# Seven half-length products in place of eight for the keys and values of the past blocks

## The chip, the cores and the metric

One Trainium2 chip, all 8 cores, each with its own query block of the same layer. The metric is the device time in microseconds of the slowest core, the median of three runs. The profile shows one execution, on core 3, the slowest of it.

## The reference

One layer of a streaming trunk: 2048 tokens, width 1024, float32. The part that matters here is the projection of the normed tokens to queries, keys and values of the attention heads (and to the recurrence's four inputs):

```python
h = rms_norm(x, attn_norm_g[l])
proj = jnp.einsum('bsd,de->bse', h, w_in[l])          # w_in: 1024 x 3584, seven groups of 512 columns
qd, kd, vd, qr, fr, ir, gr = jnp.split(proj, SPLIT_POINTS, axis=-1)
kd = rms_norm(kd.reshape(B, S, 2 * DIFF_HEADS, DIFF_HEAD_DIM), k_norm_g[l])
```

Every core needs keys and values of all 2048 tokens; attention, the gated recurrence, the output projection and a SwiGLU block follow.

## The kernel before

Three stages follow each other in one program: the projection (`project_own_and_keys`), the mixing (`mix_tokens`: attention scores against all keys, the recurrence, and the projections F and I) and the feed-forward. The tokens are cut into 8 blocks of 256, the core's own block first (block 0), then seven past blocks; a block has two tiles of 128 tokens. The weights come in groups of 512 columns: K, V, Q, RQ, GATE, F, I.

A float32 product is made of three products in the format fp32r: an operand is split into a high part (ScalarE, `split_high`, L334 for tokens, L343 for weights with the norm's gain) and the rest, a low part (VectorE, `split_low`, L420 and L426), and a unit adds high times high, high times low and low times high in one PSUM bank (`unit`, L573 to L575). A unit is one tile against one group: 8 slices of 128 rows, 24 matmuls of 512 columns. Each past block has four units, K and V for two tiles; K and V weights stay split in SBUF. Units take four PSUM banks in turn.

Pieces of 512 KB (half a block of tokens, or a quarter of a group's weights) come through a ring of raw slots on SP's queue: four slots of their own, and at the start four more that other tensors own later. The order of pieces is written out in `pieces_at`. A piece is released by VectorE after its low part, and the next load in its slot waits for that on SP (`ring_free`); stores of finished keys and values stand in the same queue, three units late (`STORE_LAG`, L261 and L269). ScalarE also squares the tokens (L326), GpSimd folds the squares (L314 to L319), TensorE sums them (`sum_squares`), and roots and reciprocals make the token norms (L350, L351, L439, L443).

Keys and queries are normed per head: ScalarE squares the unit with the token's scale (L373), VectorE reduces (L461), ScalarE takes the root (L375), VectorE the reciprocal (L464) and the product (L466); two units later TensorE transposes the tile (`turn_norm`), ScalarE makes the high part in the stage tile (`norm_high`, L360), VectorE the low part (`norm_low`, L450), and SP stores both. Before it writes a stage tile again, ScalarE waits for the store of the block before it. Values are scaled by ScalarE (L384) and stored.

All engines run their instructions in the order written: for each unit first the split of the pieces put there, then roots, then the stage copy of the unit two before, then what finishes the unit.

## Time and profile before

| what | value |
|---|---|
| median of 3 runs | 748.7 us (748.49 to 748.7) |
| the profiled execution | 748.75 us, span of its slowest core 747.0 us |
| TensorE matmul busy | 723.2 us (97%), 4388 matmuls |
| VectorE busy | 396.4 us (53%) |
| ScalarE busy | 350.7 us (47%) |
| GpSimd busy | 102.8 us (14%) |
| DMA | 116.21 MB, mean 156 GB/s |

Busy time is the time in which an instruction of that engine runs. Matmuls overlap, so TensorE's busy time says when it has work and not how fast it is; the distance from one matmul's start to the next one's says that. Idle time of an engine that is not the bottleneck costs nothing. The granted clock in the stretches is TensorE's.

### The profile page before, as it was taken

How to read it: one execution, taken by the hardware profiler on the slowest of the kernel's cores; microseconds unless marked ns; L12 is line 12 of the kernel's file. 1: busy time of each engine (PE TensorE's matmuls, PEld its weight loads, DVE VectorE, ACT ScalarE, POOL GpSimd, SP SyncE). 2: the span in 40 equal slices, each digit the busy share in tenths (PEclk: the TensorE clock that was granted, in tenths of full speed). 3: DMA queues.
4: the chain of work that ended last, by engine and by line, in shares of the span. 5: the costliest groups of instructions: out<-in, count | busy, mean ns of one | idle time of the engine just before them, and what ended most of it. 6: DMA issues, size and time to landing. Idle time of an engine off the chain costs nothing. (4 is left out here: it accounts for less than half of the span.)

```text
span 747.0 us, 11125 instructions; the slowest of 8 cores (738.4 to 747.0 us)
## 1 busy us (share of the span) xinstructions
PE 723.2 (97%) x4388; PEld 622.5 (83%) x4388; DVE 396.4 (53%) x613; ACT 350.7 (47%) x479; POOL 102.8 (14%) x94
## 2 busy tenths in 40 slices
PE   4998999999999999999999999999999999999998
PEld 3886898888888888888898989898888888888886
DVE  4663736374254345273837272634785655576541
ACT  5644645554424355262626263535756533356330
POOL 3200220232301970010302020000100000000000
PEclk9999999999999999999999999999999999999999
DMA  8465467555096838352735364364785566774901
GB/s 253 141 171 147 141 157 209 113 170 142 12 230 183 227 110 223 74 156 71 185 76 152 90 165 122 104 184 127 233 265 137 179 193 177 201 201 140 301 4 56
DMA packets 67731, 116.21 MB, mean 156 GB/s; under 512 B 5056, under 2 KB 32960, under 8 KB 67680
## 3 DMA queue, kind: packets, MB, share of 16 engines
q1 hardware_dynamic: 67632, 115.37, 56.0%
q8 instruction: 35, 0.57, 0.3%
q14 instruction: 16, 0.13, 0.1%
q0 software_dynamic: 48, 0.13, 0.1%
HBM read 99.76 MB, written 15.73 MB: 155 GB/s over the span
## 5 line engine op out<-in xcount | busy, mean ns | idle before, releaser
L1652 DVE TENSOR_TENSOR ff_w_lo<-ff_raw,ff_w_hi 128x1024 fp32r<-128x1024 f32 x74 | 87.8, 1231 | 23.3 <-ACT ff_w_hi L1553 22.8
L1553 ACT ACTIVATE ff_w_hi<-ff_raw 128x1024 fp32r<-128x1024 f32 x74 | 73.4, 1053 | 21.9 <-PE ff_prod L1853 21.2
L1887 PE MATMUL ff_prod<-ff_w_hi,ff_h_hi 128*128 128x512 f32 (+1 forms) x192 | 71.9, 374 | 0.0
L1889 PE MATMUL ff_prod<-ff_w_hi,ff_h_lo 128*128 128x512 f32 (+1 forms) x192 | 71.4, 372 | 0.0
L1888 PE MATMUL ff_prod<-ff_w_lo,ff_h_hi 128*128 128x512 f32 (+1 forms) x192 | 71.3, 371 | 0.0
L1099 DVE CUSTOM_DVE_ANT_0 mix_expo<-mix_scores,mix_past_mask 128x512 f32<-128x512 f32 x48 | 33.1, 691 | 71.5 <-PE mix_scores L1245 71.5
L993 ACT ACTIVATE mix_wt<-mix_turned 128x512 f32<-128x512 f32 x32 | 19.2, 599 | 59.8 <-PE mix_turned L1272 59.4
L1889 PEld LDWEIGHTS ff_prod<-ff_w_hi,ff_h_lo 128*128 128x128 f32 x192 | 36.2, 188 | 6.3
L1888 PEld LDWEIGHTS ff_prod<-ff_w_lo,ff_h_hi 128*128 128x128 f32 x192 | 36.2, 188 | 6.2
L1887 PEld LDWEIGHTS ff_prod<-ff_w_hi,ff_h_hi 128*128 128x128 f32 x192 | 36.2, 188 | 6.1
L1099 DVE CUSTOM_DVE_ANT_0 mix_expo<-mix_scores,mix_own_mask 128x512 f32<-128x512 f32 x16 | 11.1, 692 | 51.5 <-PE mix_scores L1245 51.5
L1220 PE MATMUL mix_prod<-in_x_hi_past,in_w_b_hi 128*128 128x256 f32 x128 | 37.9, 296 | 0.0
L1220 PE MATMUL mix_prod<-in_x_hi_own,in_w_b_hi 128*128 128x256 f32 x128 | 37.6, 294 | 0.0
L1221 PE MATMUL mix_prod<-in_x_lo_own,in_w_b_hi 128*128 128x256 f32 x128 | 36.1, 282 | 0.0
L1221 PE MATMUL mix_prod<-in_x_lo_past,in_w_b_hi 128*128 128x256 f32 x128 | 36.1, 282 | 0.0
L1222 PE MATMUL mix_prod<-in_x_hi_past,in_w_b_lo 128*128 128x256 f32 x128 | 36.1, 282 | 0.0
L1222 PE MATMUL mix_prod<-in_x_hi_own,in_w_b_lo 128*128 128x256 f32 x128 | 36.1, 282 | 0.0
L1851 PE MATMUL ff_prod<-ff_w_hi,ff_f_hi 128*128 128x512 f32 x88 | 34.3, 390 | 0.0
L1853 PE MATMUL ff_prod<-ff_w_hi,ff_f_lo 128*128 128x512 f32 x88 | 34.2, 389 | 0.0
L1852 PE MATMUL ff_prod<-ff_w_lo,ff_f_hi 128*128 128x512 f32 x88 | 34.2, 389 | 0.0
L982 ACT ACTIVATE mix_expo<-mix_expo,all_neg_max 128x2048 f32<-128x2048 f32 x16 | 32.1, 2004 | 3.9 <-DVE all_neg_max L1108 3.8
L314 POOL TENSOR_TENSOR all_attended<-all_attended 128x512 f32<-128x512 f32 x8 | 12.6, 1576 | 154.2 <-ACT all_attended L326 154.2
(289 smaller groups left out, 1937.7 us busy)
## 6 DMA issues: line engine op xcount, KB each, us to landing
mix_keys<-keys SPq DMA_DIRECT2D x64, 256.0 KB, 4.7
proj_raw<-in_w_in SPq DMA_DIRECT2D x26, 512.0 KB, 7.7
ff_raw<-in_w_gate SPq DMA_DIRECT2D x22, 512.0 KB, 6.5
ff_raw<-in_w_up SPq DMA_DIRECT2D x22, 512.0 KB, 5.3
ff_raw<-in_w_down SPq DMA_DIRECT2D x22, 512.0 KB, 7.3
mix_v<-values SPq DMA_DIRECT2D x30, 256.0 KB, 4.2
proj_raw<-in_x_t SPq DMA_DIRECT2D x13, 512.0 KB, 7.7
keys<-proj_stage_hi SPq DMA_DIRECT2D x16, 256.0 KB, 4.1
```

The lines of the kernel that those rows point to most:

```text
L1099: nc.vector.tensor_tensor_reduce(out=expo[:, m, n * BANK:(n + 1) * BANK], in0=scores[k % 2][:], in1=mask, scale=1.0, scalar=2 * MASKED, op ...
L1220: pe.matmul(dst, wh[:, c, feat], xh[:, c, :], start=c == 0, stop=False)
L1221: pe.matmul(dst, wh[:, c, feat], xl[:, c, :], start=False, stop=False)
L1222: last = pe.matmul(dst, wl[:, c, feat], xh[:, c, :], start=False, stop=c == KS - 1)
L1553: nc.scalar.activation(w_hi[i % SPLITS][:], raw[i % RING][:], ACT.Copy).then_inc(hi_made, 1)
L1652: nc.vector.tensor_tensor(w_lo[i % SPLITS][:], raw[i % RING][:], w_hi[i % SPLITS][:].bitcast(F32), ALU.subtract).then_inc(lo_made, 1)
L1851: pe.matmul(out[:], hi[:, k, tok], wh[:, cols], start=first, stop=False)
L1852: pe.matmul(out[:], hi[:, k, tok], wl[:, cols], start=False, stop=False)
L1853: last = pe.matmul(out[:], lo[:, k, tok], wh[:, cols], start=False, stop=final)
L1887: pe.matmul(out, h_hi[:, k + m, tok], wh[:, m, :], start=k + m == 0, stop=False)
L1888: pe.matmul(out, h_hi[:, k + m, tok], wl[:, m, :], start=False, stop=False)
L1889: last = pe.matmul(out, h_lo[:, k + m, tok], wh[:, m, :], start=False, stop=k + m == KS - 1)
```

## The change

The own block comes first and whole: K, Q, V, RQ and GATE for block 0, ten units called jobs 0 to 9. Then each of the seven past blocks is made as a 2 x 2 product of matrices: its two token tiles against the two halves of the 1024 rows (a11, a12; a21, a22), times the halves of K and V (b11 and b21 of K, b12 and b22 of V). A form of Strassen's scheme needs seven products of half length in place of eight, 12 matmuls each, in the order p1, p6, p2, p7, p5, p4, p3. Four of them take sums of token parts, made by GpSimd (`combine_x`), and four take sums of weight parts, made once by all three other engines: "pair" works load the matching parts of K and V a second time, in four works for the operands of p7 and p6 and in four more for those of p5 and p4. Each work loads two pieces of 512 KB. All seven token operands of a block are split by themselves (`a_high`, `a_low`), 512 wide, six jobs ahead, and `p2` adds to the bank of `p1`, `p7` and `p4` to that of `p6`, `p3` to that of `p5`, so VectorE must have read the bank in between (`add_product`), and ScalarE keeps a copy of p1.

Squares are taken in quarters through one buffer, so that ScalarE waits for GpSimd's fold of the one before. The ring's slots are given out by a small planner: the slot that was released first among those still usable. Four slots may be used longest (0 to 3), slot 4 until job 3, slot 6 until job 5, slot 5 until job 7, slot 7 until job 29. The result for the pieces around the first past block, by its rule: x(1) stays in slots 3 and 0 from job 6 to job 13; the eight pieces of the second pass go through slots 1, 2 and 7, the second half of each of its pairs in the slot of a half that the pair before releases. On SP the store of a job stands behind the loads put at the jobs before it. The mixing stage takes its first scores in another order (the last bank of keys at the end, for both maps), finishes the last norm itself, lays its tiles out in another order and loads keys earlier; the feed-forward issues four loads before a wait in place of after it. F, I and the own tokens are loaded near the end (the tokens a second time, "again").

The core of the diff:

```diff
-    units = [(g, b, i) for g in (K, V) for b in range(2) for i in range(TT)] + [(Q, 0, i) for i in range(2)]
-    for b in range(2, BLOCKS - 2):
-        units += [(g, b, i) for g in (K, V) for i in range(TT)]
-        units += [({2: RQ, 3: GATE}[b], 0, i) for i in range(2)] if b in (2, 3) else []
-
-    units += [(g, b, i) for g in (K, V) for b in range(BLOCKS - 2, BLOCKS) for i in range(TT)]
-    N = len(units)
...
+    PRODUCTS = ("p1", "p6", "p2", "p7", "p5", "p4", "p3")
+    NP = len(PRODUCTS)
+    jobs = [(g, 0, i) for g in (K, Q, V, RQ, GATE) for i in range(2)]
+    OWN = len(jobs)
+    jobs += [(p, b, 0) for b in range(1, BLOCKS) for p in PRODUCTS]
+    N = len(jobs)
...
+    def bank_of(n):
+        p, b, i = jobs[n]
+        if n < OWN:
+            return n % 5
+        return BANK_A[(b - 1) % 3] if p in ("p1", "p2") else BANK_B if p in ("p5", "p3") else BANK_C
...
+    works_at = {n: [] for n in range(-1, N + 1)}
+    works_at[-1] = [("own", 0), ("w", K, 0), ("w", K, 1), ("own", 1), ("w", K, 2), ("w", K, 3)]
+    works_at[0] = [("w", Q, q) for q in range(4)]
+    works_at[2] = [("w", V, 0), ("w", V, 1)]
+    works_at[3] = [("w", V, 2), ("w", V, 3)]
+    works_at[4] = [("w", RQ, 0), ("w", RQ, 1)]
+    works_at[5] = [("w", RQ, 2), ("w", RQ, 3)]
+    works_at[6] = [("pair", 1, 0), ("w", GATE, 0), ("pair", 1, 1), ("w", GATE, 1), ("w", GATE, 2), ("a", 1, 0)]
+    works_at[8] = [("w", GATE, 3), ("pair", 1, 2), ("a", 1, 1), ("pair", 1, 3), ("a", 1, 2)]
+    works_at[10] = [("a", 1, 3), ("pair", 2, 0), ("pair", 2, 1)]
+    works_at[11] = [("a", 1, 4), ("pair", 2, 2)]
+    works_at[12] = [("pair", 2, 3), ("a", 1, 5)]
+    works_at[13] = [("a", 1, 6)]
+    for n in range(job(2, 0), N):
+        works_at[max(n - 6, 14)].append(("a", 1 + (n - OWN) // NP, (n - OWN) % NP))
+    last = BLOCKS - 1
+    works_at[job(last, 2)] += [("w", G_F, 0), ("w", G_F, 1)]
+    works_at[job(last, 3)] += [("w", G_F, 2), ("w", G_F, 3)]
+    works_at[job(last, 4)] += [("again", 0), ("again", 1)]
+    works_at[job(last, 5)] += [("w", G_I, 0)]
+    works_at[job(last, 6)] += [("w", G_I, 1), ("w", G_I, 2)]
+    works_at[N] += [("w", G_I, 3)]
+    works = [w for n in range(-1, N + 1) for w in works_at[n]]
...
+    usable_until = {RING: 3, RING + 1: 7, RING + 2: 5, RING + 3: job(BLOCKS // 2 - 1, "p3") - 1}
...
+        taken = min(free, key=lambda r: gone[r])
+        if slots[taken]:
+            step = max(step, released_at[slots[taken][-1]] - 1)
+        slots[taken].append(piece)
+        loads_at[step].append(piece)
...
+    SUMMED_AFTER = {9: 1, **{job(b, "p4"): b + 1 for b in range(1, BLOCKS - 1)}}
+    ROOTS_AT = {0: 0, 10: 1, **{job(b, "p3"): b + 1 for b in range(1, BLOCKS - 1)}}
...
+            for n in range(-1, N + STORE_LAG):
+                if STORE_LAG <= n < job(BLOCKS - 1, "p5") + STORE_LAG:
+                    store(n - STORE_LAG)
+                for piece in loads_at[n] if n <= N else ():
                     load(piece)
...
+            def fold(b, j):
+                k = 4 * b + j
+                pool.wait_ge(sq_made, k + 1)
+                if j == 0:
+                    if b:
+                        pool.wait_ge(sums_done, b)
+                    nc.gpsimd.tensor_tensor(folded_sq[:], sq[:, 0:TB], sq[:, TB:2 * TB], ALU.add).then_inc(folded, 1)
+                    return
+                nc.gpsimd.tensor_tensor(sq[:, 0:TB], sq[:, 0:TB], sq[:, TB:2 * TB], ALU.add).then_inc(fold_half, 1)
+                pool.wait_ge(fold_half, 3 * b + j)
+                pool.wait_ge(folded, k)
+                nc.gpsimd.tensor_tensor(folded_sq[:], folded_sq[:], sq[:, 0:TB], ALU.add).then_inc(folded, 1)
+            def combine_x(b, step):
+                a11, a12, a21, a22 = (x_part(b, t, h) for t in range(2) for h in range(2))
+                count = 4 * (b - 1) + step
+                if count:
+                    pool.wait_ge(combined_x, count)
+                if step == 0:
+                    for k in range(2):
+                        wait_landed(pool, ("x", b, k))
+                    if b > 1:
+                        pool.wait_ge(a_lo, a_index(b - 1, PRODUCTS.index("p5")) + 1)
+                    out = nc.gpsimd.tensor_tensor(s1_work, a21, a22, ALU.add)
+                elif step == 1:
+                    pool.wait_ge(sq_made, 4 * b + 2)
+                    out = nc.gpsimd.tensor_tensor(a21, a11, a21, ALU.subtract)
+                elif step == 2:
+                    pool.wait_ge(a_lo, a_index(b, 0) + 1)
+                    out = nc.gpsimd.tensor_tensor(a11, s1_work, a11, ALU.subtract)
+                else:
+                    pool.wait_ge(a_lo, a_index(b, PRODUCTS.index("p2")) + 1)
+                    pool.wait_ge(sq_made, 4 * b + 4)
+                    out = nc.gpsimd.tensor_tensor(a12, a12, a11, ALU.subtract)
+                out.then_inc(combined_x, 1)
...
+            def square(b, j):
+                k = 4 * b + j
+                if k:
+                    act.wait_ge(folded, k)
+                part = raw_of(("x", b, j // 2))[:, 2 * (j % 2):2 * (j % 2) + 2, :]
+                nc.scalar.activation(sq.rearrange("p (k n) -> p k n", n=TB), part, ACT.Square).then_inc(sq_made, 1)
...
+            def a_high(work):
+                _, b, pos = work
+                k = a_index(b, pos)
+                if pos == 0:
+                    for half in range(2):
+                        wait_landed(act, ("x", b, half))
+                if b > 1:
+                    act.wait_ge(unit_done, job(b - 1, pos) + 1)
+                elif pos >= 3:
+                    act.wait_ge(unit_done, OWN)
+                if PRODUCTS[pos] in ("p5", "p7", "p6", "p3"):
+                    act.wait_ge(combined_x, 4 * (b - 1) + {"p5": 1, "p7": 2, "p6": 3, "p3": 4}[PRODUCTS[pos]])
+                if pos == 0:
+                    square(b, 0)
+                nc.scalar.activation(a_place(pos)[0], a_source(b, pos), ACT.Copy).then_inc(a_hi, 1)
+                if pos < 3:
+                    square(b, pos + 1)
...
+            def pair_high(work):
+                k = pairs.index(work)
+                b11, b12, b21, b22 = pair_parts(work)
+                g0, g1 = g_col[:, work[2]:work[2] + 1], g_col[:, HALF + work[2]:HALF + work[2] + 1]
+                for half in range(2):
+                    wait_landed(act, work + (half,))
+                if work[1] == 1:
+                    nc.scalar.activation(b22, b22, ACT.Copy, scale=g1)
+                    nc.scalar.activation(b12, b12, ACT.Copy, scale=g0).then_inc(pair_scaled, 1)
+                    act.wait_ge(unit_done, 6)
+                else:
+                    nc.scalar.activation(b11, b11, ACT.Copy, scale=g0).then_inc(pair_scaled, 1)
+                    act.wait_ge(unit_done, OWN)
+                for n, (src, (hi, lo)) in enumerate(zip((b12, b11) if work[1] == 1 else (b12, b21), pair_targets(work))):
+                    if work[1] == 1:
+                        act.wait_ge(*((pair_sub, k + 1) if n == 0 else (pair_sum, k + 1)))
+                    else:
+                        act.wait_ge(pair_sum, PASS + 3 * (k - PASS) + (1, 3)[n])
+                    nc.scalar.activation(hi, src, ACT.Copy).then_inc(pair_hi, 1)
...
+                    dve.wait_ge(pair_scaled, k + 1)
+                    count = PASS + 3 * (k - PASS)
+                    nc.vector.scalar_tensor_tensor(out=b12, in0=b12, scalar=g0, in1=b11, op0=ALU.mult, op1=ALU.subtract).then_inc(pair_sum, 1)
+                    dve.wait_ge(pair_sum, count + 1)
+                    nc.vector.scalar_tensor_tensor(out=b22, in0=b22, scalar=g1, in1=b12, op0=ALU.mult, op1=ALU.subtract).then_inc(pair_sum, 1)
+                    dve.wait_ge(pair_sum, count + 2)
+                    nc.vector.scalar_tensor_tensor(out=b21, in0=b21, scalar=g1, in1=b22, op0=ALU.mult, op1=ALU.subtract).then_inc(pair_sum, 1)
+                for n, (src, (hi, lo)) in enumerate(zip((b12, b11) if work[1] == 1 else (b12, b21), pair_targets(work))):
+                    dve.wait_ge(pair_hi, 2 * k + n + 1)
+                    last = nc.vector.tensor_tensor(lo, src, hi.bitcast(F32), ALU.subtract)
+                last.then_inc(pair_lo, 1)
+                dve.wait_ge(pair_lo, k + 1)
+                for half in range(2):
+                    release(dve, work + (half,))
...
+            def add_product(n, out, kept):
+                p, b, _ = jobs[n]
+                nc.vector.tensor_tensor(out, prod[bank_of(n)][:], kept, ALU.add).then_inc(added, 1)
+                dve.wait_ge(added, sum_of(b, p))
+                dve.sem_inc(prod_free[bank_of(n)], 1)
...
+                if p == "p6":
+                    add_product(n, with_p6, first_sum)
+                elif p == "p7":
+                    if b == 1:
+                        dve.wait_ge(gate_stored, 16 * CH)
+                    add_product(n, with_p7, first_sum)
+                elif p in ("p5", "p3"):
+                    v = value_jobs.index(n)
+                    dve.wait_ge(v_stored[v % 2], 16 * (v // 2))
+                    dve.wait_ge(added, sum_of(b, "p7" if p == "p5" else "p6"))
+                    add_product(n, v_stage[v % 2], with_p7 if p == "p5" else with_p6)
+                elif p == "p4":
+                    add_product(n, second_keys, first_sum)
...
+            def product(n):
+                p, b, _ = jobs[n]
+                pos = PRODUCTS.index(p)
+                wait_bank(n)
+                pe.wait_ge(a_lo, a_index(b, pos) + 1)
+                if b == 1:
+                    pe.wait_ge(lo_made, plain.index(("w", V, 3)) + 1)
+                    if p in ("p6", "p7"):
+                        pe.wait_ge(pair_lo, HALF)
+                    elif p in ("p5", "p4"):
+                        pe.wait_ge(pair_lo, 2 * HALF)
+                out, (ah, al), (bh, bl) = prod[bank_of(n)], a_place(pos), b_place(p)
+                for k in range(HALF):
+                    pe.matmul(out[:], ah[:, k, :], bh[:, k, :], start=k == 0 and p in ("p1", "p6", "p5"), stop=False, skip_group_check=True)
+                    pe.matmul(out[:], ah[:, k, :], bl[:, k, :], start=False, stop=False, skip_group_check=True)
+                    last = pe.matmul(out[:], al[:, k, :], bh[:, k, :], start=False, stop=k == HALF - 1, skip_group_check=True)
                 last.then_inc(unit_done, 1)
...
+    FIRST_SCORES = [(r, n) for r in range(2) for n in range(KEY_BANKS - 1)] + [(r, KEY_BANKS - 1) for r in range(2)]
+    SCORES = [(r, n) for r in range(2) for n in range(KEY_BANKS)]
```

## Rows read from the trace of the kernel before

**Rows 1.** Busy time by stretch: length, busy time (instructions) of each engine, PEclk, DMA share, GB/s.

```profile
0.00:24.57 24.57, 13.48 (x55) 11.12 (x55) 12.14 (x19) 15.21 (x18) 8.54 (x14) 1.00 0.85 256
24.57:74.33 49.76, 46.56 (x215) 38.28 (x214) 27.29 (x44) 24.91 (x42) 4.01 (x5) 1.00 0.55 141
74.33:240.58 166.25, 166.25 (x812) 139.22 (x813) 87.39 (x126) 81.24 (x128) 33.74 (x31) 1.00 0.58 150
240.58:747.00 506.42, 496.92 (x3309) 433.87 (x3307) 269.62 (x424) 229.31 (x293) 56.53 (x46) 1.00 0.55 154
```

**Rows 2.** Timeline: start, length, engine, instruction; early matmuls, and steady ones.

```profile
11.66 0.63 PE L595 MATMUL proj_prod<-in_w_a_lo,in_x_hi_own 128*128 128x512 f32 x1
12.08 0.63 PE L596 MATMUL proj_prod<-in_w_a_hi,in_x_lo_own 128*128 128x512 f32 x1
...
24.57 0.39 PE L573 MATMUL proj_prod<-in_w_a_hi,in_x_hi_past 128*128 128x512 f32 x1
...
25.25 0.39 PE L573 MATMUL proj_prod<-in_w_a_hi,in_x_hi_past 128*128 128x512 f32 x1
```

**Rows 3.** Timeline of TensorE where the third stretch begins and ends.

```profile
74.33 0.47 PE L573 MATMUL proj_prod<-in_w_a_hi,proj_x_hi 128*128 128x512 f32 x1 [3.20 <-DVE proj_x_lo L420]
74.65 0.39 PE L574 MATMUL proj_prod<-in_w_a_lo,proj_x_hi 128*128 128x512 f32 x1
...
240.58 0.28 PE L1220 MATMUL mix_prod<-in_x_hi_own,in_w_b_hi 128*128 128x256 f32 x1
240.70 0.28 PE L1221 MATMUL mix_prod<-in_x_lo_own,in_w_b_hi 128*128 128x256 f32 x1
```

**Rows 4.** Groups by line and shape, ScalarE, projection: busy us, mean ns.

```profile
L350 ACT ACT_TABLE_LOAD x3 | 3.8, 1283 | 0.1
L350 ACT ACTIVATE proj_rms_bc<-proj_sums,all_eps 128x256 f32<-128x256 f32 x8 | 3.8, 470 | 10.3 <-PE proj_sums L539 10.1 <-ACT all_rv L384 0.2
```

**Rows 5.** The same groups of VectorE.

```profile
L443 DVE RECIPROCAL in_rstd_bc<-proj_rms_bc 128x256 f32<-128x256 f32 x8 | 14.0, 1753 | 1.2
L420 DVE TENSOR_TENSOR in_x_lo_own<-proj_raw,in_x_hi_own 128x1024 fp32r<-128x1024 f32 x2 | 2.5, 1226 | 5.4 <-ACT in_x_hi_own L334 5.2
L477 DVE TENSOR_TENSOR all_rq<-proj_prod,in_rstd_bc 128x512 f32<-128x512 f32 x2 | 1.4, 686 | 0.1
```

**Rows 6.** Timeline of the first norm.

```profile
26.08 0.69 ACT L373 ACTIVATE proj_norm<-proj_prod,all_rstd 128x512 f32<-128x512 f32 x1 [0.23 <-DVE all_rstd L439]
26.88 0.69 DVE L461 TENSOR_REDUCE proj_head_sum<-proj_norm 128x8 f32<-128x512 f32 x1 [0.83 <-ACT proj_norm L373]
27.60 0.30 ACT L375 ACTIVATE proj_head_rms<-proj_head_sum,all_eps 128x8 f32<-128x8 f32 x1 [0.83 <-DVE proj_head_sum L461]
28.17 0.75 DVE L466 SCALAR_TENSOR_TENSOR proj_norm<-proj_prod,all_rstd,proj_head_rrms 128x512 f32<-128x512 f32 x1
```

**Rows 7.** Timeline of the first stores of keys and the copy that waits for them.

```profile
44.63 1.31 SPq L269 DMA_DIRECT2D keys<-proj_stage_hi  x2
...
45.44 2.55 ACT L343 ACTIVATE in_w_b_hi<-proj_raw 128x512 fp32r<-128x512 f32 x4
...
53.82 0.69 ACT L360 ACTIVATE proj_stage_hi<-proj_turned,proj_qk_gs 128x512 fp32r<-128x512 f32 x1 [5.83 <-DMA keys<-proj_stage_lo]
```

**Rows 8.** Timeline of GpSimd's folds, alone and beside VectorE.

```profile
25.12 1.29 POOL L314 TENSOR_TENSOR all_score<-all_score 128x512 f32<-128x512 f32 x1
26.49 0.74 POOL L316 TENSOR_TENSOR all_score<-all_score 128x256 f32<-128x256 f32 x1
...
181.29 2.23 POOL L314 TENSOR_TENSOR all_attended<-all_attended 128x512 f32<-128x512 f32 x1 [14.27 <-ACT all_attended L326]
182.41 2.20 DVE L420 TENSOR_TENSOR proj_x_lo<-proj_raw,proj_x_hi 128x1024 fp32r<-128x1024 f32 x1
```

**Rows 9.** DMA issues from 31 to 36 us (KB, landing); landing of all ring loads.

```profile
proj_raw<-in_w_in SPq DMA_DIRECT2D x2, 512.0 KB, 4.6
...
DMA to landing us min/median/max: 3.7/7.9/14.9
```

More of the change, by code:

```diff
@@ new lines, in project_own_and_keys, with pieces_of @@
+    works_at[job(last, 6)] += [("w", G_I, 1), ("w", G_I, 2)]
+    works_at[N] += [("w", G_I, 3)]
+    works = [w for n in range(-1, N + 1) for w in works_at[n]]
+    def pieces_of(work):
+        kind = work[0]
+        if kind == "a":
+            return [("x", work[1], k) for k in range(2)] if work[2] == 0 else []
+        if kind == "own":
+            return [("x", 0, work[1])]
+        if kind == "pair":
+            return [work + (half,) for half in range(2)]
+        return [work]
+    order = [p for w in works for p in pieces_of(w)]
@@ new lines, in project_own_and_keys @@
+    releases = [p for w in works for p in ([("x", w[1], k) for k in range(2)] if w[0] == "a" and w[2] == NP - 1 else
+                                           [] if w[0] == "a" else pieces_of(w))]
+    plain = [w for w in works if w[0] in ("own", "w", "again")]
+    pairs = [w for w in works if w[0] == "pair"]
+    released_at, released_by = {}, {}
+    for n in range(-1, N + 1):
+        for w in works_at[n]:
+            for piece in [("x", w[1], k) for k in range(2)] if w[0] == "a" and w[2] == NP - 1 else () if w[0] == "a" else pieces_of(w):
+                released_at[piece], released_by[piece] = n, w
@@ new lines, in project_own_and_keys @@
+    usable_until = {RING: 3, RING + 1: 7, RING + 2: 5, RING + 3: job(BLOCKS // 2 - 1, "p3") - 1}
+    slots = [[] for _ in range(2 * RING)]
+    loads_at = {n: [] for n in range(-1, N + 1)}
+    step = -1
+    for piece in order:
+        first = min(k for k, w in enumerate(works) if piece in pieces_of(w))
+        gone = [works.index(released_by[s[-1]]) if s else -1 for s in slots]
+        free = [r for r in range(2 * RING) if released_at[piece] <= usable_until.get(r, N) and gone[r] < first]
+        taken = min(free, key=lambda r: gone[r])
[3 more added lines that the diff above has]
+        loads_at[step].append(piece)
```

797 lines of the change are left out of this document (453 added, 344 removed).

## The prediction

> **What bounds the kernel now.** I read the table of stretches first [rows 1]. It cuts the profiled execution where the trace shows a boundary: the own block's keys end at 24.57, the keys of block 2 begin at 74.33, the projection ends at 240.58. In the third stretch TensorE is busy in every microsecond of 166.25, VectorE in 87.39, ScalarE in 81.24. Only the first two stretches leave TensorE idle (24.57 - 13.48 = 11.09 before its first matmul, 49.76 - 46.56 = 3.20 later). So the part that the change touches is bound by matmul count, and six past blocks take (166.25 - 22.4)/6 = 23.97 us each; the 22.4 is the two units of RQ (96 matmuls of 256 columns, 0.12 apart [rows 3]) and the two of GATE (48 of 0.2267, next). Next the pitch of the matmuls: three in 0.68 us, 0.2267 each, though one is listed as 0.39 long, because they overlap [rows 2]. The start and end of the third stretch are single rows [rows 3].
>
> **What is removed.** Each past block has 8 x 12 = 96 matmuls of 512 columns and would have 7 x 12 = 84. That is 12 x 7 = 84 matmuls fewer, 84 x 0.2267 = 19.0 us. Everything else in the change has to stay beside TensorE for this to arrive. TensorE's own need per block becomes 84 x 0.2267 = 19.04, plus the transposes and sums that stay (23.97 - 96 x 0.2267 = 2.2): about 21.
>
> **Prices of the added work.** A 512-wide ScalarE copy or square follows the one before it after 0.64 (four in 2.55) [rows 7]; from PSUM it takes 0.69 [rows 6], a table load 1.28, the first of two roots 0.47 (0.7 with the small one) [rows 4]. On VectorE a PSUM addition takes 0.69, a subtraction of a 1024-wide piece 1.23 (so 0.62 for half), the row reciprocal 1.75 [rows 5]. GpSimd takes 1.29 for 512 and 0.74 for 256 columns when alone [rows 8]. A norm runs square 0.69, reduce 0.69, root 0.30, reciprocal, product 0.75 through two engines: 28.92 - 26.08 = 2.8 [rows 6]; other scaled operations are taken at that 0.75. A pair of 512 KB loads alone lands 4.6 us after issue [rows 9]. Handoffs between engines take some 0.05 to 0.15 in these rows, and I use 0.1.
>
> **The start: a chain of loads.** ScalarE and VectorE take all preparation in program order, so I followed that order. The first six pieces are split by 20.1 (19.4 now; the squares in two halves wait for GpSimd). Then ScalarE has: Q0 to Q3 5.2 (25.3), roots with table load 1.95 (27.3), norm of K's first tile 2.1 (29.4), second tile, behind the row reciprocal, 3.8 (33.2), V0 and V1 2.6, one stage copy and Q's first norm 3.4 (39.2), V2 and V3 2.6, stage copy and second norm 3.4 (45.2), RQ0 and RQ1 2.6 (47.8). TensorE loses only 2.4 so far, waiting for V2.
> Its next instruction, the stage copy of Q, needs the own keys stored. On SP that store now stands behind a pair load which waits for RQ1's release at 49.4 (VectorE). From the first of these four stores to the copy it released, the trace has 53.82 - 44.63 = 9.2 [rows 7]. So ScalarE stands until 49.9 + 9.2 = 59.1, and everything behind it: the copy of V, RQ2, RQ3.
> From there: two stage copies, two V copies, RQ2 and RQ3, exponential with table load 7.1 (66.2); pair (1,0) 4.3, in which ScalarE, GpSimd and VectorE take turns; GATE0 1.3; pair (1,1) 4.2; GATE1 and GATE2 2.6 (78.6). The second half of x(1) takes the slot that pair (1,1) left at 76.8 and lands at 81.4; copy and two squares with the fold between them 2.9 (84.3); two sigmoids with their VectorE products 4.4; GATE3 1.3 (90.0); pair (1,2) 4.3, an operand and a square 1.3. Pair (1,3) is issued as pair (1,2) lets go of its slots at 95.0, lands at 99.7 and is released at 104.6. The last square and folds bring sum_squares(1) to 107; TensorE has it ahead of p1 and idles from about 94.
> The second pass (operands of p5 and p4) has three ring slots for pieces that need two: x(1) holds two of the others, the rest have gone back to their owners. Each pair's second half therefore loads when the pair before is released. A hop is 4.6 landing [rows 9], then scale 0.65, three chained VectorE steps 2.4, copy 0.65, subtraction 0.62, handoffs 0.35: 9.3. Four hops: 104.6 + 37.2 = 141.8. p5 can start then; without waits TensorE would be there at 24.6 + 8 x 5.44 + 4 x 2.72 = 79. Bounds: a hop is no shorter than 8.3 (the shortest landing is 3.7) and could be 12.6 with the median of 7.9 [rows 9]; I take 9.3, as few loads fly then.
> The second half of x(2) follows the last pair (lands 146.5). Its squares, folds and combinations alternate between ScalarE and GpSimd for 11.7, then a copy, a stage copy, and the addition of p5 at 160.4, which p3 needs for its bank. p3, two root and norm rounds and the stage copy bring ScalarE to the end of block 2's copy of p1 at 170.1.
>
> **The steady blocks: a round through three engines.** From ScalarE's copy of p1 to the next: square, copy, square with one fold between 2.3; fold 1.5, two combinations 2.7 and handoffs on GpSimd, for which the operand of p6 waits (6.9); copy, square 1.3; p2's square, reduce, root 1.9 (10.0); VectorE's reciprocal and product, two operand subtractions, the addition of p7, a stage subtraction, the addition of p5 4.6 (14.6); value copy and operand copy 1.3, operand subtraction and the addition of p4 1.4 (17.4); p4's norm 2.9; subtraction, reciprocal, addition of p3 1.6 (21.9); value copy, operand copy, stage copy, copy of p1 2.6: 24.5. TensorE needs 21, so it would wait 3.5 per block, and the saved matmuls are lost in a round of about today's 23.97. Bounds: 21 (TensorE alone) and 27 (GpSimd at its slow rows).
> The last block has no next operands, but the splits of F, the reloaded x and I: 17.6 from its copy of p1 to the end of p3.
>
> **The sum.** Projection ends at 170.1 + 5 x 24.5 + 17.6 = 310.2, against 240.6: +69.6. The mixing stage has the same work; its new order of first scores could save the 1 us gaps at its start or cost as much where the last keys are stored later; I take 0, bounds -4 and +4. The profiled execution took 748.75 with 747.0 of span, and the median is 748.7, so the sum holds for both: 748.7 + 69.6 = 818.3.
>
> **GpSimd beside VectorE.** The trace shows collisions: a 512-wide GpSimd addition takes 2.23 in place of 1.29, and a VectorE subtraction 2.20 in place of 1.23, when they run together [rows 8]. The change puts four 512-wide and seven 256-wide GpSimd operations into each block. The Trainium skill (SBUF — State Buffer, "SBUF: two separate sides") says that a VectorE operation with two SBUF inputs and a GpSimd operation exclude each other for the whole instruction; by that rule, the trace agrees. It would make each of the seven operand subtractions of a block wait.
>
> **Rivals.**
> (a) Not slower: the preparation is hidden, and the 84 matmuls are all that changes: 748.7 - 19.0 = 730. It decides if p5 of block 1 is fed by 79, or its delay stays under 19 (by 98). For it speaks that ScalarE and VectorE are half idle in every stretch [rows 1]; against it that the three-slot chain by itself is 37 us long and starts behind pair (1,3).
> (b) Start as computed, or up to 10 shorter, and steady blocks at TensorE's 21: 818.3 - 5 x 3.5 = 801, or 791. It needs VectorE and GpSimd to run ahead of ScalarE more than program order lets me see.
> (c) Collisions on the round: 0.94 longer for two combinations and one fold in each of five rounds, 14, and 4 at the start: 836.
> (d) TensorE falls to half pace in the waits. Its first matmuls came 0.42 apart, not 0.2267 [rows 2], though the granted clock reads 1.00 there [rows 1]; after the 3.2 us gap the next came 0.32 later [rows 3]. In the long waits of the start this costs 1.6 each, mostly beside the chain; in the steady blocks, whose gaps are shorter than 3.2, it would cost up to 84 x 0.2 x 6 = 100. The Trainium skill (TensorE: Matmul & The Clock Gate, "Part 1: The HAM clock gate") has the slow level as the default that activity lifts; by that rule the long waits end with slow matmuls, and no run here shows waits like these.
>
> **How the numbers follow.** Forecast (806 to 830) 0.52, (b) 0.26, (c) 0.12, (a) 0.05, (d) or longer 0.05. Prediction 818. The range reaches over (b) and (c): 785 to 842. A measurement tells about 0.2% from no change. Faster 0.05 (all of (a)), same 0.01, slower 0.94.
>
> **What would show it.** In the trace after: a first block whose p5 starts near 142 with ScalarE or VectorE of the last pair as releaser; ScalarE idle for a keys store near 50 to 59; two or three idle stretches over 5 us on TensorE between 70 and 145; steady blocks 24 to 25 apart with TensorE idle some 3.5 in each, waiting for VectorE additions. Blocks 21 apart speak for (b). p5 of block 1 before 100 makes the prediction wrong.

## The result and the profile after

The changed kernel takes **836.9 us** beside 748.8 of the kernel before on the same chip: **1.117 times as long, 95% interval 1.115 to 1.119**. The profiled execution took 834.9 with 832.8 of span, 85.8 more than the 747.0 before; tables and timelines are of its slowest core, core 6. In some executions one die runs slower at a lower granted clock, and all times and ratios here leave these out.

The table of stretches of the kernel after, cut where sum_squares(1) begins, where the copies of p1 of block 2 and of the last block end, and where the first matmul of the mixing stage starts. Columns as in [rows 1]: length, busy time and instructions of each engine, granted clock, share of the DMA engines, GB/s.

```profile
0.00:109.00 109.00, 68.49 (x310) 56.09 (x311) 60.52 (x93) 57.94 (x93) 23.43 (x29) 0.88 0.60 184
109.00:170.00 61.00, 38.74 (x123) 29.77 (x124) 33.82 (x49) 24.86 (x43) 13.19 (x13) 0.72 0.37 114
170.00:296.46 126.46, 113.12 (x496) 90.12 (x494) 79.55 (x111) 58.60 (x111) 51.46 (x54) 0.96 0.32 100
296.46:321.36 24.90, 16.98 (x66) 13.20 (x65) 15.28 (x22) 11.15 (x17) 0.00 (x0) 0.86 0.87 254
321.36:832.80 511.44, 498.51 (x3313) 435.73 (x3311) 279.79 (x445) 234.60 (x302) 56.90 (x47) 0.99 0.50 156
```

TensorE did lose its 84 matmuls (4304 in place of 4388 over the span), but it is idle for 40.5 of the first 109.0 us, 22.3 of the next 61.0, 13.3 of the steady stretch and 7.9 of the last. The projection ends at 321.36, not 240.58: +80.8. What follows takes 511.4, not 506.4 [rows 1]: +5.0.

The second stretch, from 109 to 170 us, holds the second pass and most of block 1; there the granted clock is lowest as well, 0.72.

**The start, timeline of the kernel after** (start, length, engine, line, instruction, idle time before it and its releaser; for SP the time of the issue).

```profile
51.65 1.32 SPq L364 DMA_DIRECT2D keys<-proj_stage_hi  x2
58.77 0.69 ACT L374 ACTIVATE proj_stage_hi<-proj_turned,proj_qk_gs 128x512 fp32r<-128x512 f32 x1 [9.43 <-DMA keys<-proj_stage_lo]
109.00 1.22 PE L800 MATMUL proj_sums<-proj_folded_sq,all_ones 128*128 128x256 f32 x2 [9.46 <-POOL proj_folded_sq L444]
111.36 0.72 ACT L549 ACTIVATE proj_raw<-proj_raw 128x512 f32<-128x512 f32 x1 [1.04 <-DMA proj_raw<-in_w_pair]
119.81 0.72 ACT L549 ACTIVATE in_rstd_bc<-in_rstd_bc,proj_raw 128x512 f32<-128x512 f32 x1 [4.62 <-DMA proj_raw<-in_w_pair]
127.97 0.72 ACT L549 ACTIVATE proj_raw<-proj_raw 128x512 f32<-128x512 f32 x1 [1.18 <-DMA proj_raw<-in_w_pair]
137.42 0.72 ACT L549 ACTIVATE in_rstd_bc<-in_rstd_bc,proj_raw 128x512 f32<-128x512 f32 x1 [5.71 <-DMA proj_raw<-in_w_pair]
142.04 0.76 PE L881 MATMUL proj_prod<-in_w_a_lo,in_x_hi_mine 128*128 128x512 f32 x1 [4.07 <-DVE proj_t L678]
```

The own keys are stored from 51.65, and ScalarE has stood 9.43 for them until 58.77 (59.1 predicted; the kernel before issued that store at 44.63 [rows 7]). Sum_squares(1) starts at 109.00 (107). The four pairs of the second pass are scaled 8.2 to 9.5 apart, and p5 of block 1 starts at 142.04 (141.8).

**One steady round, timeline of the kernel after.** It begins at 195.05, when the copy of p1 ends, and ends with the next copy at 220.28.

```profile
196.00 0.73 POOL L439 TENSOR_TENSOR proj_folded_sq<-all_attended 128x256 f32<-128x256 f32 x1 [6.79 <-ACT all_attended L502]
197.48 0.74 POOL L441 TENSOR_TENSOR all_attended<-all_attended 128x256 f32<-128x256 f32 x1 [0.74 <-ACT all_attended L502]
198.30 0.74 POOL L444 TENSOR_TENSOR proj_folded_sq<-proj_folded_sq,all_attended 128x256 f32<-128x256 f32 x1
199.00 1.29 POOL L460 TENSOR_TENSOR proj_raw<-proj_raw 128x512 f32<-128x512 f32 x1
200.37 1.30 POOL L463 TENSOR_TENSOR proj_raw<-all_attended,proj_raw 128x512 f32<-128x512 f32 x1
201.78 0.63 ACT L534 ACTIVATE in_x_hi_other<-proj_raw 128x512 fp32r<-128x512 f32 x1 [4.38 <-POOL proj_raw L463]
205.64 0.66 PE L393 MATMUL proj_turned<-all_ident,proj_norm 128*128 128x128 f32 x4 [1.88 <-DVE proj_norm L728]
207.66 0.50 PE L881 MATMUL proj_prod<-proj_t,in_x_lo_mine 128*128 128x512 f32 x1 [1.37 <-DVEq L697]
```

ScalarE's split of the operand of p6 waits 4.38 for three folding additions and two combinations in a row on GpSimd. p2's norm stands behind it, so TensorE waits 1.88 for the norm, then 1.37 for a bank that an addition frees. The six copies from block 2 to block 7 end at 170.00 to 296.46, five rounds of 25.3.

**The last block, timeline of the kernel after.**

```profile
310.75 2.21 ACT L515 ACTIVATE in_x_hi_other<-proj_raw 128x1024 fp32r<-128x1024 f32 x2 [5.75 <-issue]
315.68 0.68 DVE L695 TENSOR_TENSOR all_rv<-proj_prod,all_gate 128x512 f32<-128x512 f32 x1
316.47 0.80 PE L881 MATMUL proj_prod<-proj_b,in_x_lo_mine 128*128 128x512 f32 x1 [5.54 <-DVEq L697]
316.63 0.47 SPq L1142 DMA_DIRECT2D mix_q_hl<-queries  x1
328.52 0.48 PE L1571 MATMUL mix_scores<-mix_keys,mix_q_hl 128*128 128x512 f32 x1 [2.26 <-DMA mix_q_lh<-queries]
334.59 0.67 DVE L1413 CUSTOM_DVE_ANT_0 mix_expo<-mix_scores,mix_own_mask 128x512 f32<-128x512 f32 x1
335.42 0.77 PE L1571 MATMUL mix_scores<-mix_keys,mix_q_hl 128*128 128x512 f32 x1 [2.87 <-DVE all_bank_max L1413]
```

ScalarE stands 5.75 for the own tokens, loaded again. The addition of p5 stands behind their split, and p3 waits 5.54 for the bank that it frees. The 12 matmuls of p3 then take 4.89 (316.47 to 321.36) in place of 2.7, most of them 0.427 apart. SP issues the mixing stage's queries only at 316.63, and TensorE waits 2.26 for them, then 2.87 for VectorE's first maximum of the scores.

### The profile page after: what moved, and what is told of

Its sections match the earlier page's. It is cut to its first block and busy times, and to the rows that moved or that the text cites. A ratio compares the mean times of both kernels' runs of the same rounds, so it can differ in the third digit from the quotient of the medians.

```text
span 832.7 us, 11475 instructions; the slowest of 8 cores (826.1 to 832.8 us)
## 1 busy us (share of the span) xinstructions
PE 742.2 (89%) x4304; PEld 631.0 (76%) x4304; DVE 468.6 (56%) x717; ACT 387.5 (47%) x564; POOL 145.2 (17%) x142
## 5 line engine op out<-in xcount | busy, mean ns | idle before, releaser
L1987 DVE TENSOR_TENSOR ff_w_lo<-ff_raw,ff_w_hi 128x1024 fp32r<-128x1024 f32 x74 | 87.8, 1230 | 23.3 <-ACT ff_w_hi L1888 23.0
L1547 PE MATMUL mix_prod<-in_x_hi_other,in_w_b_hi 128*128 128x256 f32 x128 | 38.2, 298 | 0.0
L1547 PE MATMUL mix_prod<-in_x_hi_mine,in_w_b_hi 128*128 128x256 f32 x128 | 37.8, 295 | 0.0
L1548 PE MATMUL mix_prod<-in_x_lo_other,in_w_b_hi 128*128 128x256 f32 x128 | 36.5, 285 | 0.0
L1549 PE MATMUL mix_prod<-in_x_hi_other,in_w_b_lo 128*128 128x256 f32 x128 | 36.5, 285 | 0.0
L1549 PE MATMUL mix_prod<-in_x_hi_mine,in_w_b_lo 128*128 128x256 f32 x128 | 36.1, 282 | 0.0
L1548 PE MATMUL mix_prod<-in_x_lo_mine,in_w_b_hi 128*128 128x256 f32 x128 | 36.1, 282 | 0.0
L1615 PEld LDWEIGHTS mix_out<-mix_v,mix_wt 128*128 128x128 f32 x232 | 30.5, 191 | 2.5
## 6 DMA issues: line engine op xcount, KB each, us to landing
ff_raw<-in_w_gate SPq DMA_DIRECT2D x22, 512.0 KB, 5.5
ff_raw<-in_w_up SPq DMA_DIRECT2D x22, 512.0 KB, 4.7
ff_raw<-in_w_down SPq DMA_DIRECT2D x22, 512.0 KB, 6.0
proj_raw<-in_w_in SPq DMA_DIRECT2D x18, 512.0 KB, 6.7
proj_raw<-in_x_t SPq DMA_DIRECT2D x16, 512.0 KB, 5.9
proj_raw<-in_w_pair SPq DMA_DIRECT2D x12, 512.0 KB, 4.3
```

The source lines that it names most:

```text
L1547: pe.matmul(dst, wh[:, c, feat], xh[:, c, :], start=c == 0, stop=False)
L1548: pe.matmul(dst, wh[:, c, feat], xl[:, c, :], start=False, stop=False)
L1549: last = pe.matmul(dst, wl[:, c, feat], xh[:, c, :], start=False, stop=c == KS - 1)
L1615: last = pe.matmul(out_bank[:, 0:P], wt[k % WT][:, t * P:(t + 1) * P], values_at(k)[:, t, :], start=kt == 0, stop=kt == SEQ // P - 1)
L1987: nc.vector.tensor_tensor(w_lo[i % SPLITS][:], raw[i % RING][:], w_hi[i % SPLITS][:].bitcast(F32), ALU.subtract).then_inc(lo_made, 1)
```

## Experiments

Twelve kernels, each an edit of the changed kernel; the edits are shown shortened. e5, e6 and e11 leave out a part of the computation and only bound what that part costs. Times are medians, ratios are to the kernel before on the same chip. The kernel before took 748.8 on the chip of the changed kernel and 749.6 to 751.2 on those of the twelve, so a difference between the times of two rows can be wrong by some 2 us. The next columns are of the profiled execution: end of block 2's copy of p1, mean of the five rounds, time from the last copy to the end of the projection, and what follows it.

| run | us | ratio, 95% interval | copy, block 2 | round | last block | after it |
|---|---|---|---|---|---|---|
| changed kernel | 836.9 | 1.117 (1.115 to 1.119) | 170.0 | 25.3 | 24.9 | 511.4 |
| e5_nopass2 | 813.9 | 1.084 (1.079 to 1.089) | 148.1 | 25.1 | 25.0 | 513.3 |
| e6_nopairs | 790.1 | 1.055 (1.052 to 1.059) | 124.9 | 25.3 | 25.1 | 512.3 |
| e1_slots | 826.8 | 1.101 (1.096 to 1.106) | 161.0 | 25.3 | 25.8 | 512.3 |
| e2_store | 834.1 | 1.111 (1.105 to 1.118) | 165.5 | 25.2 | 23.2 | 519.3 |
| e3_squares | 826.6 | 1.104 (1.099 to 1.109) | 169.8 | 23.3 | 24.4 | 513.9 |
| e7_finish | 834.5 | 1.115 (1.111 to 1.120) | 172.2 | 24.4 | 21.4 | 516.3 |
| e4_again | 837.7 | 1.116 (1.107 to 1.124) | 174.1 | 25.2 | 18.6 | 520.2 |
| e10_queue | 837.2 | 1.114 (1.110 to 1.119) | 170.8 | 25.2 | 24.4 | 514.3 |
| e8_all | 819.0 | 1.094 (1.090 to 1.099) | 159.9 | 23.9 | 23.4 | 516.5 |
| e9_three | 811.6 | 1.081 (1.076 to 1.085) | 159.5 | 23.4 | 25.0 | 512.5 |
| e12_best | 814.6 | 1.084 (1.080 to 1.089) | 158.5 | 23.3 | 19.8 | 517.8 |
| e11_bound | 775.0 | 1.032 (1.029 to 1.036) | 117.7 | 23.3 | 27.3 | 512.1 |

### The pair weights: e5_nopass2, e6_nopairs

```diff
 # e5_nopass2; e6_nopairs drops ("pair", 1, k) from works_at[6] and [8] too
-    works_at[10] = [("a", 1, 3), ("pair", 2, 0), ("pair", 2, 1)]
-    works_at[11] = [("a", 1, 4), ("pair", 2, 2)]
-    works_at[12] = [("pair", 2, 3), ("a", 1, 5)]
+    works_at[10] = [("a", 1, 3)]
+    works_at[11] = [("a", 1, 4)]
+    works_at[12] = [("a", 1, 5)]
```

> The four jobs that load and combine the weights of the second pass are left out (p5 and p4 then multiply by whatever weights lie in their tiles, so that part of the computation is left out). If the second pass is the chain I forecast, p5 of block 1 starts at 112 to 120 in place of 142.04, x(2) is loaded some 25 earlier, and the kernel ends 22 to 30 earlier: 807 to 815 against the changed kernel's 836.9. If the start is held by something else (the tokens of block 2, TensorE's pace at its lower clock level), p5 moves but the end moves by under 10: above 826.

> Both passes over the pairs of weights are left out (p6, p7, p5 and p4 multiply by weights that lie in other tiles; that part of the computation is left out). This bounds what the seven products give when their weights cost nothing. If the two passes with the keys store that they delay are nearly the whole loss of the start, block 1 follows the own block at TensorE's pace, its copy of p1 ends near 85 in place of 126, that of block 2 near 112 in place of 170, the rounds stay at 25, and the end comes 55 to 62 earlier: 775 to 782, still above the 748.8 of the kernel before, since a round of 25 is longer than its 23.97. If the start is slow for another reason (tokens, TensorE's lower clock level), the end stays above 795; if the steady rounds are stretched by what the start leaves late, they fall to 21 and the end below 755.

The second pass is worth 23.0 (813.9, as expected), though p5 of block 1 starts at 124.69, not at 112 to 120. Without the first as well it is 790.1, not 775 to 782: another 23.8. The copy of p1 of block 1 ends at 93.5, not 85, and block 1 takes 31.4 from there to the next copy, not 27. Timeline of e6_nopairs:

```profile
51.91 0.33 SPq L413 DMA_DIRECT2D in_rstd_bc<-in_x_t  x1
52.28 1.32 SPq L364 DMA_DIRECT2D keys<-proj_stage_hi  x2
59.46 0.69 ACT L374 ACTIVATE proj_stage_hi<-proj_turned,proj_qk_gs 128x512 fp32r<-128x512 f32 x1 [9.49 <-DMA keys<-proj_stage_lo]
```

The keys store does not wait for a pair's load as such, but for whatever load comes next on SP for the slot of RQ1; here it is the first half of x(1). ScalarE stands as long as before. Why block 1 is longer was not tried.

### The second pass and the keys store: e1_slots, e2_store

```diff
 # e1_slots: the staging tile of the own values, free by then, takes pieces of the second pass
 # (SP also waits there until the own values are stored)
-        free = [r for r in range(2 * RING) if released_at[piece] <= usable_until.get(r, N) and gone[r] < first]
+        free = [r for r in range(2 * RING) if (released_at[piece] <= usable_until.get(r, N)
+                or (r == RING and piece[:2] == ("pair", 2))) and gone[r] < first]
 # e2_store: SP stores the own keys at step 3, ahead of that step's load
+                if n == 3:
+                    store(1)
```

> The second pass gets a fourth ring slot (the tile that staged the own values, free by then), so both halves of two pairs can be in flight; nothing else changes. If the chain of load and processing in three slots is the cost, a pair no longer waits for the one before to let go of its second half, a hop falls from 8.4 to 9.4 towards the 4.3 of its arithmetic, p5 of block 1 starts near 130 (142.04 before), and the end comes 9 to 13 earlier: 824 to 828. If the loads are limited by how much the DMA engines move, more of them in flight land later by as much, and the end stays within 3 of 836.9.

> The store of the own block's keys is issued on SP before the load of pair (1,1), which waits for the release of a slot, not behind it. If this order is what keeps ScalarE idle until 58.8 (9.43 before the stage copy of Q), the stage copy comes at about 53, and first pass, second pass and end each come about 5.5 earlier: 831.5, p5 of block 1 at 136.5. If the pair's loads set the pace of the first pass anyway, the idle time moves to them and the end stays within 1.5 of 836.9.

Timeline of e1_slots:

```profile
110.07 0.71 ACT L554 ACTIVATE all_rv<-all_rv,proj_raw 128x512 f32<-128x512 f32 x1
114.21 0.71 ACT L554 ACTIVATE proj_raw<-proj_raw 128x512 f32<-128x512 f32 x1
121.94 0.72 ACT L554 ACTIVATE proj_raw<-proj_raw 128x512 f32<-128x512 f32 x1 [0.44 <-DMA all_rv<-in_w_pair]
126.08 0.72 ACT L554 ACTIVATE proj_raw<-proj_raw 128x512 f32<-128x512 f32 x1 [0.39 <-DMA in_rstd_bc<-in_w_pair]
131.97 0.39 PE L886 MATMUL proj_prod<-in_w_a_lo,in_x_hi_mine 128*128 128x512 f32 x1
```

From the first pair's scaling to the last one's it takes 16.0, not 26.1; two pairs whose pieces lie in the ring follow each other by 4.1. p5 starts at 131.97 with no wait before it, the end is 10.1 earlier. So it was the slots, not the DMA engines. Timeline of e2_store:

```profile
46.27 1.32 SPq L364 DMA_DIRECT2D keys<-proj_stage_hi  x2
54.55 0.69 ACT L374 ACTIVATE proj_stage_hi<-proj_turned,proj_qk_gs 128x512 fp32r<-128x512 f32 x1 [4.93 <-DMA keys<-proj_stage_lo]
```

ScalarE is free 4.2 earlier and p5 starts at 136.49, as expected. In time it is inconclusive: 834.1, not 831.5, and the interval holds the changed kernel's 1.117. The execution that was profiled loses 7.9 behind the projection; over the eight cores of that execution the median span is 825.3, against 830.0.

### The steady round: e3_squares, e7_finish

```diff
 # e3_squares, from block 2 on (sq[k % 2 if b > 1 else 0] everywhere)
-        sq = mixed.attended[:, 0]
+        sq = [mixed.attended[:, 0], mixed.k_tok[:]]
-                    act.wait_ge(folded, k)
+                    act.wait_ge(folded, k - (1 if b > 1 and j else 0))
                     fold(b, 0)
-                    fold(b, 1)
                     combine_x(b, 1)
                     combine_x(b, 2)
+                    fold(b, 1)
 # e7_finish, ScalarE and VectorE, from p1 of block 1 on
-                for work in works_at[n]: ...
                 finish(n)
+                for work in works_at[n]: ...
```

> From block 2 on ScalarE's squares alternate between two tiles, and GpSimd makes the first two combinations ahead of the second fold. If the 4.4 that ScalarE stands for the operand of p6 (behind square, fold, square, two half folds and two combinations) sets the round, that operand comes 2.0 earlier and the rounds go from 25.05 to between 23 and 24: the end 6 to 11 earlier, 826 to 831. If the round is set by TensorE's pitch or clock, or by collisions of GpSimd and VectorE, which stay, it stays within 0.5 of 25.05.

> From block 1's p1 on, ScalarE and VectorE take the finish of a job ahead of the split of the operands that are next in their order, so the norm of p2 and the additions no longer stand behind the operand that waits for GpSimd. If program order on these two engines sets the round, ScalarE's idle 4.4 is filled with p2's norm, and TensorE's two waits of a block (1.9 for the norm of p2, 1.4 for the bank of p4) shrink: round 22 to 23.5, end 8 to 17 earlier, 820 to 829. If GpSimd's chain alone sets it (the operand of p6 of the next block is then as late as now and the wait only moves), or TensorE's pitch does, the round stays within 0.5 of 25.05.

e3_squares gives the round that was expected, 23.3, and 826.6. Timeline of one of its rounds, from its copy's end at 193.01:

```profile
195.07 1.34 POOL L461 TENSOR_TENSOR proj_raw<-proj_raw 128x512 f32<-128x512 f32 x1 [0.36 <-ACT all_k_tok L503]
196.49 1.29 POOL L464 TENSOR_TENSOR proj_raw<-all_attended,proj_raw 128x512 f32<-128x512 f32 x1
197.90 0.63 ACT L535 ACTIVATE in_x_hi_other<-proj_raw 128x512 fp32r<-128x512 f32 x1 [2.97 <-POOL proj_raw L464]
```

The operand of p6 comes 4.9 after the copy, not 6.7, and TensorE's wait for p2's norm is under 0.9. So the chain of squares, folds and combinations, which ends on GpSimd, set the round. In e7_finish that wait is under 0.9 too, but the round only falls to 24.4 and the end by 2.4: a miss. Its projection ends 6.0 earlier, and then TensorE waits 7.00 for queries. Program order alone does not set the round.

### The end of the projection: e4_again, e10_queue

```diff
 # e4_again
-    works_at[job(last, 4)] += [("again", 0), ("again", 1)]
-    works_at[job(last, 5)] += [("w", G_I, 0)]
+    works_at[job(last, 5)] += [("again", 0), ("again", 1), ("w", G_I, 0)]
 # e10_queue: SP skips these two loads; at the end of GpSimd's projection program
+            for piece in LATE:    # quarters 2 and 3 of I
+                pool.wait_ge(released, ...)
+                pool.dma_start(raw_of(piece), ...)
```

> In the last block the split of the reloaded own tokens goes one job later, behind the finish of p5, in ScalarE's and VectorE's order. If ScalarE's 5.75 wait for these tokens (until 310.75) is what holds the addition of p5 and so TensorE before p3 (5.54 until 316.47, then matmuls at half pitch), that gap is gone and the projection ends at about 315 in place of 321.4; the mixing stage keeps its length, so the end comes 5 to 7 earlier: 830 to 832. If the wait only reappears in front of the mixing stage, which needs the same tokens, the end stays within 2 of 836.9.

> One edit to the changed kernel: the last two loads of weights (quarters 2 and 3 of I), which wait on SP for a ring slot until 313.2, are issued by GpSimd, so that SP gets to the masks, queries and first keys of the mixing stage behind them. If SP's order is what made the mixing stage's start longer (5.0 of the loss, among it 2.26 of waiting for queries), the queries are loaded by 310, that wait is gone and the end comes 2 to 5 earlier: 832 to 835. If the transfers themselves are what is late (the DMA engines are 0.87 busy between 310 and 330), the wait moves to the keys and the end stays within 1.5 of 836.9.

In e4_again the last block takes 18.6, near the 17.6 that I had priced, but nothing arrives (837.7): the rival was right. Timeline of e4_again behind its projection, which ends at 318.57:

```profile
332.52 0.76 PE L1570 MATMUL mix_scores<-mix_keys,mix_q_hl 128*128 128x512 f32 x1 [6.00 <-DMA mix_q_lh<-queries]
349.89 0.79 PE L1570 MATMUL mix_scores<-mix_keys,mix_q_hl 128*128 128x512 f32 x1 [4.46 <-DMA mix_keys<-keys]
```

It waits 6.00 for queries and 4.46 for keys. In e10_queue the queries are issued at 310.43 and the wait for them is gone, yet the time is the same (837.2): the next wait is longer. The rival had the time right, but the wait did not move to the keys. Timeline of e10_queue:

```profile
310.13 1.06 ACT L528 ACTIVATE in_x_hi_other<-proj_raw 128x1024 fp32r<-128x1024 f32 x1 [3.73 <-issue]
310.43 0.45 SPq L1155 DMA_DIRECT2D mix_q_hl<-queries  x1
333.99 0.67 DVE L1426 CUSTOM_DVE_ANT_0 mix_expo<-mix_scores,mix_own_mask 128x512 f32<-128x512 f32 x1
334.81 0.47 PE L1584 MATMUL mix_scores<-mix_keys,mix_q_hl 128*128 128x512 f32 x1 [4.82 <-DVE all_bank_max L1426]
```

TensorE waits 4.82 for VectorE's first maximum (2.87 in the changed kernel). In VectorE's order this maximum stands behind the splits of the own tokens and of I and the additions of p5, p4 and p3. It starts at 334.59 in the changed kernel and at 333.99 here, 0.6 earlier, as ScalarE's split of the own tokens at the head of that order does (310.75 and 310.13). So it is this order of work that the mixing stage's first scores wait for, once the queries are there. That is read from the two traces; no run changes it.

### Together: e8_all, e9_three, e12_best, e11_bound

e9_three joins e1, e2 and e3; e8_all adds e4 and e7 to these; e12_best adds e4 and e10 to e9_three; e11_bound is e6 with e2 and e3.

> The fourth ring slot in the second pass, the keys store ahead of the load of pair (1,1), the two square tiles with the combinations first, the finish ahead of the splits, and the own tokens split one job later, together. By the sum of the single causes: slots 10 (run), store 2 to 5, rounds of 22 to 23 in place of 25.1 in the five steady blocks 10 to 15, the later split nothing by itself: 836.9 - 22 to 30 = 807 to 815. If the causes hide one another (a start that is earlier only meets later loads, a shorter round meets TensorE), 818 or more. It stays slower than the kernel before in either case, as the first pass still stands ahead of block 1.

> Only the three changes that shortened the projection by themselves and left its end alone: the fourth ring slot of the second pass, the keys store ahead of the load of pair (1,1), the two square tiles with the combinations first. If they add up: slots 10, squares 10, store 2 to 4, so 836.9 - 22 to 24 = 813 to 815. If what the run with five changes lost (819.0, its queries 10.1 late in front of the mixing stage) comes with any earlier end of the projection, 818 to 822.

> The three changes of the run with three, the own tokens split one job later, and the last weight loads on GpSimd's queue. If the later split saves 6 of the projection and only SP's order in front of the mixing stage gave it back, this is 6 to 10 below the run with three: 804 to 809. If it is given back by the transfers in front of the mixing stage in any order, it is within 3 of that run. Slower than the kernel before in either case.

> The run without pairs (790.1; p6, p7, p5 and p4 multiply by weights that lie in other tiles, so that part of the computation is left out), with the keys store earlier and the two square tiles as well: the most that this order of work gives if the weights of the sums cost nothing. Rounds of 23.3 in place of 25.1 (5 rounds, 9 to 10) and a keys store some 4 earlier: 775 to 778. If it is near or below 748.8, the weights are the only thing that stands against the change; if it stays above 765, the tokens' combinations and the start of the past blocks cost more than the 84 matmuls (19.0) by themselves.

e9_three is the best that computes everything: 811.6, 25.3 below the changed kernel, where the three alone add up to 23.2 (10.1, 2.8 and 10.3). e8_all is 7.4 above it: the finish ahead of the splits lengthens its rounds, and it waits 10.11 for queries. e12_best ends the projection 6.5 earlier than e9_three and is no faster. Timeline of e12_best, then of e9_three:

```profile
293.45 0.56 POOL L513 DMA_DIRECT2D proj_raw<-in_w_in  x1 [29.89 <-DVEq L285]
304.16 1.33 ACT L532 ACTIVATE in_w_a_hi<-proj_raw 128x512 fp32r<-128x512 f32 x2 [3.20 <-DMA proj_raw<-in_w_in]
307.25 0.69 DVE L715 TENSOR_TENSOR all_rv<-proj_prod,all_score 128x512 f32<-128x512 f32 x1 [0.31 <-DVE in_w_a_lo L658]
```

```profile
292.55 0.33 SPq L418 DMA_DIRECT2D proj_raw<-in_w_in  x1
306.68 0.69 DVE L703 TENSOR_TENSOR all_rv<-proj_prod,all_score 128x512 f32<-128x512 f32 x1 [0.31 <-DVE in_w_a_lo L646]
```

The own tokens that are split later also let go of their slots later, but quarter 2 of I is issued only 0.9 later than in e9_three (293.45, 292.55). It lands 10.7 after its issue, against 6.5 there, with the queries and first keys of the mixing stage issued ahead of it. p3's addition stands behind its split: 307.25, against 306.68. So most of what e12_best loses here is the slower landing, and less the slot; how much the other loads do to it was not tried apart.

e11_bound is 775.0, as expected, 23.8 above the kernel before on its chip (751.2), though its pair weights cost nothing. Its projection ends at 261.22, 20.6 later than before, and what follows takes 512.0, 5.6 longer. Its stretches from the copy of p1 of block 1 on, cut at the copies of blocks 2 and 7 and at the end of the projection:

```profile
88.53:117.67 29.14, 23.90 (x102) 19.46 (x101) 18.20 (x26) 13.56 (x25) 12.99 (x12) 0.88 0.07 18
117.67:233.91 116.24, 109.75 (x497) 87.05 (x495) 80.02 (x110) 57.81 (x111) 54.09 (x54) 1.00 0.38 114
233.91:261.22 27.31, 19.79 (x65) 15.11 (x65) 15.41 (x23) 11.47 (x18) 0.00 (x0) 0.76 0.86 226
```

Even here a round is 23.25, 0.7 below the 23.97 of before, where the missing matmuls are worth 2.7; and block 1 takes 29.1, the last one 27.3.

## Why the prediction was right, and where it was wrong

**The direction and the main cause were right.** The pair weights cost 46.8 by e6_nopairs. On the chain that the forecast adds up, the stage copy came at 58.77 (59.1), sum_squares(1) at 109.00 (107), p5 of block 1 at 142.04 (141.8), and the copy of p1 of block 2 ended at 170.0 (170.1). Rival (a), hidden preparation, fails by these waits. One reason was off: the keys store waits for the slot's next load, pair or not.

**That these marks agree so closely is in part luck.** The keys store was issued 1.75 later than forecast (51.65, not 49.9), and the copy came 7.1 behind it, not 9.2. The second pass began 2.2 late (its first pair was scaled at 111.36; 104.6 + 4.6 makes 109.2), and its next three hops took 26.1, not 27.9.

**The forecast was 16.2 short, in three terms of the sum:**

- *"The last block ... 17.6 from its copy of p1 to the end of p3"*: 24.9, +7.3. I listed the reloaded own tokens as a split without the load ahead of it. SP issues that load at 301.89, right behind the stores of keys, and the two pieces land 8.8 after their issue in the median, where a pair alone takes 4.6 [rows 9]; the DMA engines are 0.87 busy in this stretch. Some 2.2 of the 7.3 is p3's slower pace behind the wait. This is the step that failed. e4_again takes the wait away (18.6), and shows that it is paid in front of the mixing stage if not here.
- *"a round of ... 24.5"*: 25.3, +4.0 over five rounds, within the bounds of 21 to 27. The order of work was right (e3_squares). What makes up the 0.8 was not tried apart; the last section has the collisions that I left to rival (c).
- *"I take 0, bounds -4 and +4"* for the mixing stage: +5.0, outside these bounds. TensorE idles 12.9 in it, 3.4 more than before, and is busy 1.6 longer; the waits of 2.26 for queries and 2.87 for VectorE's first maximum are new. That the queries are issued late is not enough to explain it: e10_queue issues them earlier, and the second wait takes over. The order of work on ScalarE and VectorE behind the own tokens is the likely cause, and it stays untested.

**Rival (b)**, rounds of 21, was excluded by the trace; even e3_squares needs 23.3. **Rival (c)** named 836, and 836.9 was measured, but not by its mechanism: it has rounds 2.8 longer and 4 more at the start, and the rounds were 0.8 longer and the start 0.1 shorter. The measured time lies above my own 806 to 830, and only the part of the range that stands for (c) holds it. The collisions are there, but fewer: of a round's seven operand subtractions two took clearly longer (1223 and 1627 ns on average, the last section), not each.

**Rival (d)** has its mechanism, not its price: slow matmuls follow the waits, but two of five steady rounds have them, and these took 25.23 and 26.08 where the other three took 25.05. That is at most 1.2 in the steady blocks. Behind them the slow pace stood on the path as well: the 2.2 of p3 in the last block, and a granted clock of 0.50 from 335.4 to 341.0, right behind the wait for the first maximum.

## What to carry to other kernels

Before counting saved matmuls, follow one block through the engines that prepare its operands and compare that round with TensorE's: here the whole prize was 2.7 us a block, and a chain of squares, folds and combinations over ScalarE and GpSimd took it back. Price the loads at both ends of a stage by the slot and the queue that they wait for, and by their landing beside other loads (8.8 here, 4.6 alone). And a stage that ends earlier pays only if all that the next one starts on comes earlier too: here 6 us saved twice in front of the mixing stage gave nothing, and issuing its queries earlier uncovered the next wait.

## What the runs showed of the hardware

**TensorE's clock in short waits.** Windows of the kernel after, around the round shown above, and groups of VectorE's operand subtractions over the steady stretch (line, operation, count, busy us, mean ns, idle time before):

```profile
204.00:208.00 4.00, 0.99 (x5) 0.71 (x6) 3.30 (x6) 2.55 (x5) 2.79 (x4) 1.00 0.00 0
208.00:212.00 4.00, 4.00 (x12) 3.17 (x11) 2.67 (x3) 1.20 (x2) 0.77 (x1) 0.57 0.01 4
```

```profile
L653 DVE TENSOR_TENSOR in_x_lo_mine<-proj_raw,in_x_lo_mine 128x512 fp32r<-128x512 f32 x11 | 7.2, 653 | 0.0
L653 DVE TENSOR_TENSOR in_x_hi_mine<-proj_raw,in_x_hi_mine 128x512 fp32r<-128x512 f32 x4 | 6.5, 1627 | 0.6
L653 DVE TENSOR_TENSOR in_x_lo_other<-proj_raw,in_x_lo_other 128x512 fp32r<-128x512 f32 x5 | 6.1, 1223 | 0.7
```

TensorE was busy for 0.99 of 4 us, and in the next 4 the granted clock was 0.57; eight matmuls came 0.427 apart, 1.2 GHz in place of 2.4. From 60 to 182 us some 60 matmuls have that pitch. In the steady rounds of e3_squares, which keep one wait of 1.37 each but the first, none has it. The Trainium skill (TensorE: Matmul & The Clock Gate, "Part 1: The HAM clock gate") has the slow level as the default that activity lifts; by that rule, the trace agrees.

**GpSimd beside VectorE.** The same subtraction of 512 columns takes 653 ns on average where GpSimd is idle in the round shown, and 1223 or 1627 at the two places in a round where it starts beside a fold or a combination. That is 1.5 us of VectorE's time a round.
